# Down projection in unsplit float32 on two column tiles of TensorE, and a shorter last norm

## The chip, the cores and the metric

The kernel runs on all 8 NeuronCores of one Trainium2 chip (two dies of four cores). Each core computes 64 of the 512 tokens; the cores exchange nothing. The metric is the device time of the slowest core, in microseconds (us).

## What is computed

One decoder layer over 512 tokens of width 1024 in float32: a mixer of three branches (a chunked gated delta rule, a short gated convolution, a forgetting attention), its residual, then a convolutional gated MLP, its residual and a last RMSNorm. The change lies in the last two lines.

```python
def rmsnorm(x, g):
    y = x * lax.rsqrt(jnp.mean(x * x, axis=-1, keepdims=True) + EPS)
    return y * g

def conv_glu_ffn(xn, w_up, conv_ffn, w_down):     # D_MODEL 1024, D_FF 2816
    h = causal_dwconv(xn @ w_up, conv_ffn)        # 3 taps
    gate, up = jnp.split(h, 2, axis=-1)
    return (jax.nn.silu(gate) * up) @ w_down

h = h + hybrid_mixer(rmsnorm(h, norm1_g), ...)
h = h + conv_glu_ffn(rmsnorm(h, norm2_g), w_up, conv_ffn, w_down)
return rmsnorm(h, norm_f)
```

## The kernel before

It is written engine by engine, with hand-placed semaphores. Weights come from HBM as one stream, in halves of 1 MB (128 partitions x 2048 float32), fetched by SyncE's queue (`fetch`, L425) into nine ring buffers in a fixed order; a fetch waits until the half that held its buffer before is consumed (L392 to L396 for split weights, the count of finished up tiles for the up projection).

Three kinds of matmul matter here. In the mixer's projections both operands are split into a high and a low part of type float32r, and products of parts are added up in PSUM: ScalarE writes the high part of a piece of weights (`hi`, L937), VectorE or GpSimd subtracts it from the raw piece for the low part (`lo_first` L1303, `lo_second` L1310, L1191). In the three branch outputs (L529) and in the up projection (L901) the operands stay float32, and the profile then shows two MATMUL records, each with a weight load of its own, for each matmul of the program.

The MLP runs last. `up_tile` (L901) takes 22 hidden tiles one after the other, each one ring half: 16 float32 matmuls with a 128 x 128 block of weights as the stationary operand and the 66 tokens (64 of its own and two ahead of them), padded to 128, as the moving one. Two such tiles make one group of the hidden layer (one PSUM bank, `acc`); for each group VectorE multiplies by the row factor of the second norm (L1722), applies the three taps (`conv`), ScalarE takes the tanh (L1172), and VectorE forms the hidden values (`hidden`, L1738 to L1746) and splits them, high rows in columns 0 to 63 of `hT`, low rows in 64 to 127. So the down projection (L921, L922) has 128 stationary columns, and for each of the 22 hidden tiles it runs four matmuls of 512 moving columns: high and low part of the weights for each of the two halves of the 1024 outputs, into the banks `gb0` and `gb1`. Its weights are split as the mixer's are; the first 15 pieces have places of their own, and `EARLY_DOWN` says which of the later ones are split behind which group of the up projection. A low part is written over the raw ring buffer.

The tail: ScalarE and VectorE copy the two banks to `ysum` (L1181, L1756), TensorE adds the high and the low rows with a constant matrix (L926), VectorE adds the residual for each half on 66 partitions (L1759), ScalarE squares and sums each half (L1161), VectorE goes from the sum to the factor in 13 small steps (L1692, L1693, then `rsqrt`, L1318 to L1323), multiplies each half by factor and gain (L1764), and SyncE stores each half (L452).

## Time and profile before

| | us |
|---|---|
| the two runs (median) | 417.72 and 430.79 (424.26) |
| the profiled execution | 417.78 |
| its span, slowest core (core 1) | 416.0 |
| spans of the 8 cores | 412.8 to 416.0 |
| around the span | 1.8 |

All numbers of the trace are of core 1 of the profiled execution unless a core is named, in us from its first instruction. PE is TensorE's matmuls, PEld its weight loads, DVE VectorE, ACT ScalarE, POOL GpSimd, SP SyncE; L901 is line 901 of the kernel. A record of a matmul includes the time until its result has left the array, so records of a stream overlap, and the pace is the distance between their starts. A merged line of the timeline gives the start of the first and the time to the end of the last of its records.

### The profile page before, as it was taken

How to read it: one execution, taken by the hardware profiler on the slowest of the kernel's cores; microseconds unless marked ns; L12 is line 12 of the kernel's file. 1: busy time of each engine (PE TensorE's matmuls, PEld its weight loads, DVE VectorE, ACT ScalarE, POOL GpSimd, SP SyncE). 2: the span in 40 equal slices, each digit the busy share in tenths (PEclk: the TensorE clock that was granted, in tenths of full speed). 3: DMA queues.
4: the chain of work that ended last, by engine and by line, in shares of the span. 5: the costliest groups of instructions: out<-in, count | busy, mean ns of one | idle time of the engine just before them, and what ended most of it. 6: DMA issues, size and time to landing. Idle time of an engine off the chain costs nothing.

```text
span 416.0 us, 6228 instructions; the slowest of 8 cores (412.8 to 416.0 us)
## 1 busy us (share of the span) xinstructions
PE 390.4 (94%) x2260; PEld 317.8 (76%) x2260; DVE 284.1 (68%) x622; ACT 180.7 (43%) x370; POOL 128.1 (31%) x118
## 2 busy tenths in 40 slices
PE   8799999688999999999999899999999999999991
PEld 3585888577888888778888688844589999999860
DVE  2768899996457655888659975257734444489995
ACT  3813644432362436656776657305310000045761
POOL 0100013144744255778995887200000000000000
PEclk9989999999999999999999999999999999999997
DMA  8992522022253032874549576698798889888800
GB/s 196 339 343 72 217 88 101 0 102 101 102 202 102 0 103 102 262 287 168 196 151 288 202 269 215 227 316 296 260 305 284 288 299 299 302 299 295 281 36 25
DMA packets 13095, 83.41 MB, mean 201 GB/s; under 512 B 1542, under 2 KB 1798, under 8 KB 3594
## 3 DMA queue, kind: packets, MB, share of 16 engines
q1 hardware_dynamic: 13066, 83.02, 59.1%
q8 instruction: 18, 0.29, 0.3%
q14 instruction: 11, 0.09, 0.1%
HBM read 82.76 MB, written 0.26 MB: 200 GB/s over the span
## 4 chain that ended last, share of the span: by engine, by line
PE 66%; DVE 18%; POOL 6%; ACT 4%; issue 3%; DMA 2%; SPq 0%; DVEq 0%; ACTq 0%; POOLq 0%
PE acc L901 19%; PE acc L529 5%; PE acc L505 4%; PE acc L506 4%; PE acc L507 4%; DVE w_l L1303 3%; PE acc L475 3%; DVE cy L1355 3%; PE acc L476 3%; PE acc L477 3%; POOL w_l L1191 3%; PE gb L921 3%; PE gb L922 2%; DMA x_in<-xT_in 2%; PE gb L675 2%
## 5 line engine op out<-in xcount | busy, mean ns | idle before, releaser
L937 ACT CAST w_h<-ring 128x512 fp32r<-128x512 f32 x152 | 90.4, 618 | 67.5 <-PE acc L477 33.8
L1191 POOL TENSOR_TENSOR w_l<-ring,w_h 128x512 fp32r<-128x512 f32 x51 | 72.7, 1433 | 44.4 <-ACT w_h L937 44.2
L1303 DVE TENSOR_TENSOR w_l<-ring,w_h 128x512 fp32r<-128x512 f32 x68 | 60.3, 896 | 30.8 <-ACT w_h L937 30.6
L901 PE MATMUL acc<-r,ring 128*128 128x128 f32 x576 | 65.5, 275 | 0.0
L901 PEld LDWEIGHTS acc<-r,ring 128*128 128x128 f32 x576 | 64.9, 192 | 0.0
L475 PE MATMUL acc<-xg_h,w_h 128*128 128x512 f32 x112 | 47.4, 423 | 0.0
L476 PE MATMUL acc<-xg_l,w_h 128*128 128x512 f32 x112 | 44.2, 395 | 0.0
L477 PE MATMUL acc<-xg_h,w_l 128*128 128x512 f32 x112 | 44.0, 393 | 0.0
L505 PE MATMUL acc<-w_h,xw_h 128*128 128x512 f32 x96 | 42.9, 447 | 1.0 <-DVE w_l L1303 0.6
L506 PE MATMUL acc<-w_l,xw_h 128*128 128x512 f32 x96 | 38.0, 396 | 0.0
L507 PE MATMUL acc<-w_h,xw_l 128*128 128x512 f32 x96 | 37.9, 395 | 0.0
L1259 POOL TENSOR_TENSOR olev<-lt,msk 128x256 f32<-128x256 f32 x24 | 21.1, 882 | 25.3 <-DVE lt L1466 20.4
L1172 ACT ACTIVATE yth<-yc 128x128 f32<-128x128 f32 x11 | 3.4, 310 | 58.6 <-DVE yc L1731 58.6
L477 PEld LDWEIGHTS acc<-xg_h,w_l 128*128 128x128 f32 x112 | 21.3, 190 | 4.9
L475 PEld LDWEIGHTS acc<-xg_h,w_h 128*128 128x128 f32 x112 | 21.4, 191 | 3.8 <-issue 0.2
L476 PEld LDWEIGHTS acc<-xg_l,w_h 128*128 128x128 f32 x112 | 21.4, 191 | 3.7 <-issue 0.2
L1722 DVE TENSOR_TENSOR u_sb<-acc,rf_row 128x264 f32<-128x264 f32 x11 | 4.7, 429 | 27.0 <-PE acc L901 18.7
L505 PEld LDWEIGHTS acc<-w_h,xw_h 128*128 128x128 f32 x96 | 18.2, 189 | 5.0 <-issue 1.0
L507 PEld LDWEIGHTS acc<-w_h,xw_l 128*128 128x128 f32 x96 | 18.0, 188 | 4.4
L506 PEld LDWEIGHTS acc<-w_l,xw_h 128*128 128x128 f32 x96 | 18.2, 189 | 3.4 <-issue 1.0
L1355 DVE SCALAR_TENSOR_TENSOR cy<-yq,prm,cy 128x511 f32<-128x511 f32 (+2 forms) x24 | 17.9, 748 | 1.4 <-ACT cy L985 0.8
L675 PEld LDWEIGHTS gb<-xi,olev 128*128 128x128 f32 x96 | 14.2, 190 | 4.7 <-issue 3.0
(321 smaller groups left out, 731.2 us busy)
## 6 DMA issues: line engine op xcount, KB each, us to landing
ring<-wstream_in SPq DMA_DIRECT2D x64, 1024.0 KB, 5.5
rows_ring<-wstream_in SPq DMA_DIRECT2D x6, 1024.0 KB, 5.8
xw_ring<-wstream_in SPq DMA_DIRECT2D x4, 1024.0 KB, 6.7
x_in<-xT_in SPq DMA_DIRECT2D x4, 512.0 KB, 9.6
ring<-wstream_in SPq DMA_DIRECT2D x2, 512.0 KB, 8.3
msk<-masks_in SPq DMA_DIRECT2D x1, 832.0 KB, 8.4
xres<-xres_in SPq DMA_DIRECT2D x1, 264.0 KB
gf<-gf_in SPq DMA_DIRECT2D x1, 264.0 KB
```

Of the source, the lines that this page charges most:

```text
L475: pe.matmul(o, wh, xh, start=start, stop=False)
L476: pe.matmul(o, wh, xl, start=False, stop=False)
L477: return pe.matmul(o, wl, xh, start=False, stop=stop)
L505: pe.matmul(o, xh[:, k, :], h, start=k == 0, stop=False)
L506: pe.matmul(o, xh[:, k, :], l, start=False, stop=False)
L507: pe.matmul(o, xl[:, k, :], h, start=False, stop=k == KT - 1).then_inc(sig["w_used"], 1)
L675: mm = pe.matmul(gb[0][:, P * i:P * i + P], olev[lev % 2][:, i, :], interleaved(xi, lev, i), start=True, stop=True)
L901: mm = pe.matmul(acc[a % 2][:, c:c + P], w[:, at_w:at_w + P], r32[:, k * ROWS:k * ROWS + P], start=k == 0, stop=k == KT - 1)
L937: act.copy(high_of(p, hf), piece_raw(p, hf)).then_inc(sig["hi_ok"], 1)
L1191: pool.tensor_tensor(low_of(p, 1), piece_raw(p, 1), high_of(p, 1).bitcast(F32), ALU.subtract)\
L1303: dve.tensor_tensor(low_of(p, 0), piece_raw(p, 0), high_of(p, 0).bitcast(F32), ALU.subtract)\
L1355: return dve.scalar_tensor_tensor(out=y[:, back:n], in0=x[:, 0:n - back], scalar=tap, in1=y[:, back:n], op0=ALU.mult, op1=ALU.add)
```

## The change

The hidden values are no longer split: `hidden` writes them as float32, 64 columns per hidden tile. The weights of the down projection are no longer split either, and ScalarE and VectorE have no part in it. For each hidden tile TensorE runs two float32 matmuls with 64 stationary columns and 512 moving ones. The one for the first half of the outputs writes partitions 0 to 63 of the bank `gb0`, the one for the second half partitions 64 to 127 of the same bank.

The first eight of the eleven halves of down weights have places of their own (`down`) and are fetched during the up projection, each queued on SyncE behind the fetch of a named up half (`AHEAD_AFTER`); the first of them waits for the residual (`r32_ok`), and so does a copy of the residual, by two DMAs within SBUF, to the layout of the output (first half of the outputs on partitions 0 to 63, second half on 64 to 127). The gain is loaded in that layout too. TensorE waits for all eight halves ahead of its first down matmul. The last three go through the ring.

The last norm works on 128 partitions and 512 columns: one addition of the residual, one squaring with its sum, a matmul of one column that adds the sums of both halves (`both`), the product with the gain beside it, eight small steps on VectorE in place of 13, then VectorE scales the first half and ScalarE the second; SyncE stores the first, ScalarE issues the store of the second. VectorE builds `both` in two steps ahead of the diagonal for the second norm's row factor.

```diff
@@ -86,18 +86,21 @@
 for _n, _j in ((0, 0), (0, 1), (1, 0), (1, 1), (0, 2), (0, 3), (1, 2), (1, 3)):
     PIECE_O[_n].append(len(PIECES))
     PIECES.append((2 * (G_O + _n) + _j // 2, _j % 2 * KT * P))
-P_DN = len(PIECES)
-PIECES += [(2 * G_DN + k // 2, k % 2 * KT * P) for k in range(KF)]
-
-
-EARLY_DOWN = [()] * 7 + [(8, 9, 10), (11, 12, 13), (14, 15, 16), (17,)]
+
+
+AHEAD = 8
 HALVES = 2 * G_DN + KF // 2
+AHEAD_AFTER = [2 * G_UP + j for j in (8, 10, 12, 14, 16, 18, 20, 21)]
 
 
 
 MORE = {2 * G_C + RING + 1: RING + 2, 2 * G_BR + RING - 9: RING, 2 * G_O + RING - 4: RING + 1}
 BUFFER, BEFORE, _turn = [], [], [(s, None) for s in range(RING)]
 for _q in range(HALVES):
+    if 0 <= _q - 2 * G_DN < AHEAD:
+        BUFFER.append(None)
+        BEFORE.append(None)
+        continue
     _s, _b = (MORE[_q], None) if _q in MORE else _turn.pop(0)
     _turn.append((_s, _q))
     BUFFER.append(_s)
@@ -106,9 +109,8 @@
 DVE_LOW = [*range(A_FK + 3), *range(P_LATE, len(PIECES))]
 
 
-PLACE = [p % 2 if p < A_FK else (p - A_FK) % 3 for p in range(P_LATE)] + [n % 5 for n in range(P_DN - P_LATE)]
-PLACE_BEFORE = [max((v for v in range(p) if PLACE[v] == PLACE[p]), default=None) for p in range(P_DN)]
-DOWN_PLACES = 15
+PLACE = [p % 2 if p < A_FK else (p - A_FK) % 3 for p in range(P_LATE)] + [n % 5 for n in range(len(PIECES) - P_LATE)]
+PLACE_BEFORE = [max((v for v in range(p) if PLACE[v] == PLACE[p]), default=None) for p in range(len(PIECES))]
 UNITS = [a for a0 in (A_K, A_V, A_FK, A_FV) for a in range(a0, a0 + H)]
 
 C_ID, C_ONE, C_FOLD = 0, 1, 2
...
+        (xg_h, xg_l, tg, o_a, o_b, oaT, zs, scT, fxT, _, hT, dn6, dn7, _, ring9) = overlay(
...
-            [("hT", [P, KF, P], F32R), ("w_h5", [P, KT * P], F32R), ("w_l5", [P, KT * P], F32R),
-             ("w_x5", [P, KT * P], F32R), ("apart", [P, 2 * KT * T - (KF + 3 * KT) * P - HALF_GRP]), ("ring9", [P, HALF_GRP])],
...
+            [("hT", [P, KF, OWN]), ("dn6", [P, HALF_GRP]), ("dn7", [P, HALF_GRP]),
...
+        w_h, w_l, down = [list(t) for t in zip(*(overlay([(f"w_h{n}", [P, KT * P], F32R), (f"w_l{n}", [P, KT * P], F32R)],
+                                                         [(f"dn{n}", [P, HALF_GRP])]) for n in range(3)))]
...
+             ("both", [P, P])])
...
+        (x_sq, zx, xs, msk, fcr, amask, state, w_h3, w_h4, w_l3, w_l4, dn3, dn4) = overlay(
...
+            [("dn3", [P, HALF_GRP]), ("dn4", [P, HALF_GRP])])
...
+        (sq, cy0, yq0, cy1, yq1, dec, kb, lt, olev1, vn, xi, xt, olev0, _, at, r32, dn5) = overlay(
...
-        down_h = w_h + w_l + [w_h4, w_l4, w_h5, w_l5, w_x5]
+            [("r32", [P, KT * ROWS + PAD]), ("dn5", [P, HALF_GRP])])
...
+        down += [dn3, dn4, dn5, dn6, dn7]
...
@@ -436,7 +428,17 @@
             fetch(1)
             sp.dma_start(ws[:, :, :], w_small.rearrange("p (k c) -> p k c", c=NARROW)).then_inc(sig["ws_in"], 16)
             for q in range(2, HALVES):
+                if BUFFER[q] is None:
+                    continue
                 fetch(q)
+                if q in AHEAD_AFTER:
+                    i = AHEAD_AFTER.index(q)
+                    if i == 0:
+                        sp.wait_ge(sig["r32_ok"], 2)
+                        for n in range(2):
+                            sp.dma_start(res2[OWN * n:OWN * n + OWN, :], res[HALO:ROWS, n * GRP:(n + 1) * GRP]).then_inc(sig["gf_in"], 16)
+                    sp.dma_start(down[i][:, :], wstream[G_DN + i // 2, :, i % 2 * HALF_GRP:(i % 2 + 1) * HALF_GRP])\
+                      .then_inc(sig["ahead_in"], 16)
                 if q == 7:
                     sp.wait_ge(sig["rstat_mm"], 1)
                     sp.dma_start(msk[:, :, :], masks_d.rearrange("p (n c) -> p n c", c=P)).then_inc(sig["cst_in"], 16)
@@ -445,11 +447,10 @@
                 if q == 2 * G_O + 1:
                     sp.wait_ge(sig["ks_mm"], LAST)
                     sp.dma_start(xres[0:ROWS, :], xres_d).then_inc(sig["xres_in"], 16)
-                    sp.dma_start(gf[0:ROWS, :], gf_d).then_inc(sig["gf_in"], 16)
-            for hf in range(2):
-                c = slice(hf * GRP, (hf + 1) * GRP)
-                sp.wait_ge(sig["out_ok"], hf + 1)
-                sp.dma_start(out[:, c], res[HALO:ROWS, c]).then_inc(sig["out_st"], 16)
+                    for n in range(2):
+                        sp.dma_start(gf2[OWN * n:OWN * n + OWN, :], gf_d[0:OWN, n * GRP:(n + 1) * GRP]).then_inc(sig["gf_in"], 16)
+            sp.wait_ge(sig["out_ok"], 1)
+            sp.dma_start(out[:, 0:GRP], gf2[0:OWN, :]).then_inc(sig["out_st"], 16)
             sp.wait_ge(sig["out_st"], 32)
 
 
@@ -913,17 +914,20 @@
 
 
             for k in range(KF):
-                p = P_DN + k
                 pe.wait_ge(sig["hid_ok"], k // 2 + 1)
+                i = k // 2
+                if i >= AHEAD:
+                    landed(pe, 2 * G_DN + i)
+                elif k == 0:
+                    pe.wait_ge(sig["ahead_in"], 16 * AHEAD)
+                w = down[i] if i < AHEAD else ring[BUFFER[2 * G_DN + i]]
                 for n in range(2):
-                    split_ready(pe, p, n)
-                    o = gb[n][:, :]
-                    pe.matmul(o, hT[:, k, :], high_of(p, n), start=k == 0, stop=False)
-                    pe.matmul(o, hT[:, k, :], low_of(p, n), start=False, stop=k == KF - 1).then_inc(sig["w_used"], 1)
-
-            for n in range(2):
-                pe.wait_ge(sig[f"ysum{n}_ok"], 1)
-                pe.matmul(fb[n][0:ROWS, :], cst[:, C_FOLD, 0:ROWS], ysum[:, n, :], start=True, stop=True).then_inc(sig["fold_mm"], 1)
+                    at_w = (k % 2 * 2 + n) * GRP
+                    mm = pe.matmul(gb[0][OWN * n:OWN * n + OWN, :], hT[:, k, :], w[:, at_w:at_w + GRP], start=k == 0, stop=k == KF - 1)
+                mm.then_inc(sig["dn_mm"], 1)
+
+            pe.wait_ge(sig["rsq_ok"], 3)
+            pe.matmul(fb[0][:, 0:1], both[:, :], rst[:, 1, 0:1], start=True, stop=True).then_inc(sig["fold_mm"], 1)
...
@@ -1174,14 +1177,13 @@
 
             for g in range(N_UP):
                 u_tanh(g)
-                if EARLY_DOWN[g]:
-                    hi_late(EARLY_DOWN[g][0], EARLY_DOWN[g][-1] + 1)
-            hi_late(EARLY_DOWN[N_UP - 1][-1] + 1, len(PIECES) - P_LATE)
-            complete(act, A_DN)
-            act.copy(ysum[:, 0, :], gb[0][:, :]).then_inc(sig["ysum0_ok"], 1)
-            for n in range(2):
-                act.wait_ge(sig["y_ok"], n + 1)
-                squares(n, 1)
+            act.wait_ge(sig["y_ok"], 1)
+            act.activation(mg[:, 0:GRP], res2[:, :], ACT.Square, accum_out=rst[:, 1, 0:1]).then_inc(sig["rsq_ok"], 1)
+            act.wait_ge(sig["gain_ok"], 1)
+            act.wait_ge(sig["rsf_ok"], 1)
+            act.activation(gf2[OWN:, :], gf2[OWN:, :], ACT.Copy, scale=rst[OWN:, 1, 3:4]).then_inc(sig["outb_ok"], 1)
+            act.wait_ge(sig["outb_ok"], 1)
+            act.dma_start(out[:, GRP:], gf2[OWN:, :]).then_inc(sig["out_st"], 16)
 
...
-            row_factor(0)
+            row_factor()
+            for n in range(2):
+                link(dve.tensor_tensor(both[:, OWN * n:OWN * n + OWN], ident[:, 0:OWN], ident[:, OWN:], ALU.add))
             dve.tensor_scalar(rf_diag[0:ROWS, :], ident[0:ROWS, 0:ROWS], rst[0:ROWS, 0, 3:4], None, ALU.mult).then_inc(sig["rfd_ok"], 1)
...
@@ -1733,36 +1737,40 @@
             def hidden(g):
 
                 pair = yc[:, g % 2, :, :].rearrange("p (j two) t -> p j two t", two=2)
-                high = hT[:, 2 * g:2 * g + 2, 0:OWN]
                 dve.wait_ge(sig["uth_ok"], g + 1)
                 dve.scalar_tensor_tensor(out=ysg[:, g % 2, :, :], in0=yth[:, g % 2, :, :], scalar=1.0, in1=pair[:, :, 0, :],
                                          op0=ALU.add, op1=ALU.mult).then_inc(sig["usg_ok"], 1)
                 dve.wait_ge(sig["usg_ok"], g + 1)
-                dve.scalar_tensor_tensor(out=h32[:, g % 2, :, :], in0=ysg[:, g % 2, :, :], scalar=0.5, in1=pair[:, :, 1, :],
-                                         op0=ALU.mult, op1=ALU.mult).then_inc(sig["h32_ok"], 1)
-                dve.wait_ge(sig["h32_ok"], g + 1)
-                dve.tensor_copy(high, h32[:, g % 2, :, :]).then_inc(sig["hidh_ok"], 1)
-                dve.wait_ge(sig["hidh_ok"], g + 1)
-                dve.tensor_tensor(hT[:, 2 * g:2 * g + 2, OWN:], h32[:, g % 2, :, :], high.bitcast(F32), ALU.subtract)\
-                    .then_inc(sig["hid_ok"], 1)
+                dve.scalar_tensor_tensor(out=hT[:, 2 * g:2 * g + 2, :], in0=ysg[:, g % 2, :, :], scalar=0.5, in1=pair[:, :, 1, :],
+                                         op0=ALU.mult, op1=ALU.mult).then_inc(sig["hid_ok"], 1)
 
             for g in range(N_UP):
                 conv(g)
                 hidden(g)
-                for p in EARLY_DOWN[g]:
-                    lo_late(p, p + 1)
-            lo_late(EARLY_DOWN[N_UP - 1][-1] + 1, len(PIECES) - P_LATE)
-            complete(dve, A_DN + 1)
-            dve.tensor_copy(ysum[:, 1, :], gb[1][:, :]).then_inc(sig["ysum1_ok"], 1)
-            for n in range(2):
-                dve.wait_ge(sig["fold_mm"], n + 1)
-                dve.tensor_tensor(res[0:ROWS, half_of(n)], res[0:ROWS, half_of(n)], fb[n][0:ROWS, :], ALU.add).then_inc(sig["y_ok"], 1)
-            row_factor(1)
-            dve.wait_ge(sig["gf_in"], 16)
-            for n in range(2):
-                h = slice(n * GRP, (n + 1) * GRP)
-                dve.scalar_tensor_tensor(out=res[0:ROWS, h], in0=res[0:ROWS, h], scalar=rst[0:ROWS, 1, 3:4], in1=gf[0:ROWS, h],
-                                         op0=ALU.mult, op1=ALU.mult).then_inc(sig["out_ok"], 1)
+
+            dve.wait_ge(sig["gf_in"], 64)
+            dve.wait_ge(sig["dn_mm"], KF)
+            dve.tensor_tensor(res2[:, :], res2[:, :], gb[0][:, :], ALU.add).then_inc(sig["y_ok"], 1)
+            dve.wait_ge(sig["y_ok"], 1)
+
+            s_, f_, w_ = (rst[:, 1, j:j + 1] for j in (2, 3, 4))
+            scale = [(-2.0) ** (3 ** n // 2) for n in range(4)]
+            back = D ** 0.5 / scale[3]
+            dve.scalar_tensor_tensor(out=gf2[:, :], in0=res2[:, :], scalar=back, in1=gf2[:, :], op0=ALU.mult, op1=ALU.mult)\
+               .then_inc(sig["gain_ok"], 1)
+            dve.wait_ge(sig["gain_ok"], 1)
+            dve.wait_ge(sig["fold_mm"], 1)
+            link(dve.tensor_scalar(s_, fb[0][:, 0:1], D * EPS, None, ALU.add))
+            link(dve.tensor_scalar(f_.bitcast(I32), s_.bitcast(I32), -0.5, float(0x5F3759DF), ALU.mult, ALU.add))
+            for n in range(3):
+                link(dve.scalar_tensor_tensor(out=w_, in0=f_, scalar=s_, in1=f_, op0=ALU.mult, op1=ALU.mult))
+                end = dve.scalar_tensor_tensor(out=f_, in0=w_, scalar=3.0 * scale[n] ** 2, in1=f_, op0=ALU.subtract, op1=ALU.mult)
+                if n < 2:
+                    link(end)
+                else:
+                    end.then_inc(sig["rsf_ok"], 1)
+            dve.wait_ge(sig["rsf_ok"], 1)
+            dve.tensor_scalar(gf2[0:OWN, :], gf2[0:OWN, :], f_[0:OWN, :], None, ALU.mult).then_inc(sig["out_ok"], 1)
```

## Rows read from the trace of the kernel before

**Rows 1.** Spans and granted clocks, the slowest core and the dies.

```profile
core 1: 416.0 us, clock 0.991
...
die 1 (median of its cores): 413.9 us, clock 0.993
```

**Rows 2.** Chain that ended last, 290 to the end: start, us, what.

```profile
316.42 67.94 PE acc L901 x608
384.36 0.23 PE gb L921
...
405.85 1.95 PE fb L926 x4
...
411.74 0.75 DVE res L1764
```

**Rows 3.** Engines by stage (PE, PEld, DVE, ACT, POOL), then PE clock, DMA share, GB/s.

```profile
305.40:384.10 78.70, 78.70 (x707) 78.70 (x706) 45.74 (x131) 12.89 (x31) 0.00 (x0) 1.00 0.86 295
384.10:405.70 21.60, 21.60 (x91) 15.81 (x89) 20.28 (x39) 14.34 (x28) 0.00 (x0) 1.00 0.50 167
390.00:395.00 5.00, 5.00 (x23) 4.06 (x22) 5.00 (x9) 5.00 (x11) 0.00 (x0) 1.00 0.97 318
```

**Rows 4.** Timeline of PE, first and last matmul of the down projection.

```profile
384.12 0.47 PE L921 MATMUL gb<-w_h,hT 128*128 128x512 f32 x1
...
405.32 0.40 PE L922 MATMUL gb<-ring_r,hT 128*128 128x512 f32 x1
```

**Rows 5.** Timeline of PE, a branch output in float32, 512 columns.

```profile
268.97 7.03 PE L529 MATMUL acc<-ring,scT 128*128 128x512 f32 x16
```

**Rows 6.** The tile fb from 400 on: ns least/median/most, first and last start.

```profile
L926 PEld LDWEIGHTS fb<-ysum,cst x4: 134/136/138, 405.8 to 406.8; 128*66 128x66 f32 x4
L926 PE MATMUL fb<-ysum,cst x4: 592/592/645, 405.8 to 407.2; 128*66 128x512 f32 x4
```

**Rows 7.** Timeline of PEld: loads of 128 columns, then two of 66.

```profile
339.87 1.31 PEld L901 LDWEIGHTS acc<-r,ring 128*128 128x128 f32 x11
...
405.85 0.19 PEld L926 LDWEIGHTS fb<-ysum,cst 128*66 128x66 f32 x2 [0.57 <-ACT ysum L1181]
```

**Rows 8.** Timeline of all engines in the tail.

```profile
406.96 0.68 DVE L1759 TENSOR_TENSOR res<-res,fb 66x512 f32<-66x512 f32 x1 [0.51 <-PE fb L926]
407.68 0.63 ACT L1161 ACTIVATE mg<-res 66x512 f32<-66x512 f32 x1 [1.88 <-DVE res L1759]
...
409.29 0.15 DVE L1692 TENSOR_TENSOR rst<-rst 66x1 f32<-66x1 f32 x1 [0.79 <-ACT mg L1161]
...
411.74 1.41 DVE L1764 SCALAR_TENSOR_TENSOR res<-res,rst,gf 66x512 f32<-66x512 f32 x2
412.51 1.23 SPq L452 DMA_DIRECT2D out<-res  x2
```

**Rows 9.** Groups by form: count, busy us, mean ns, idle before.

```profile
L554 PE MATMUL fb<-cst,sq 128*128 128x1 f32 x32 | 4.1, 249 | 0.7 <-ACT sq L977 0.7
...
L985 ACT ACTIVATE cy<-yq,prm 128x512 f32<-128x512 f32 x8 | 5.8, 723 | 19.2 <-DVE yq L1363 19.2
...
L940 ACT ACT_TABLE_LOAD x1 | 1.3, 1283 | 0.7 <-PEq L1873 0.7
...
L1566 DVE TENSOR_SCALAR pr<-pr,fst 128x512 f32<-128x512 f32 x4 | 3.4, 843 | 0.1
```

**Rows 10.** Timeline of SyncE's queue: fetches in the up projection.

```profile
337.94 14.62 SPq L425 DMA_DIRECT2D ring<-wstream_in  x5
```

**Rows 11.** Stretches of cores 0, 3: columns as in rows 3.

```profile
12.00:30.00 18.00, 16.70 (x78) 12.82 (x77) 13.72 (x29) 9.14 (x14) 2.12 (x3) 1.00 1.00 322
...
305.00:340.00 35.00, 35.00 (x316) 35.00 (x315) 15.19 (x49) 1.45 (x5) 0.00 (x0) 1.00 0.95 289
```

**Rows 12.** Timeline of DVE and of ACT: the second norm's row factor.

```profile
308.24 0.25 DVE L1708 TENSOR_SCALAR rf_diag<-cst,rst 66x66 f32<-66x66 f32 x1
...
316.45 0.22 ACT L1167 COPY rf_row<-fb 128x66 f32<-128x66 f32 x1 [10.81 <-PE fb L906]
```

80 lines of the change are left out of this document (31 added, 49 removed).

## The prediction

> **What bounds the kernel now.** I first looked at the spans and clocks of all cores: the eight spans lie within 3.2 us of each other (the table of times), and TensorE's mean clock on the slowest core was 0.991 of full speed [rows 1]. So no core and no slow clock sets the time, and core 1 can stand for all. Next the chain that ended last: from 305.4 on it is TensorE without a gap, through the up projection (until 384.1), then through the down projection (until 405.7), and after that a chain of single steps, copy, fold, squares, small steps, scaling and store [rows 2]. The stage table says the same in other terms: PE is busy 78.7 of 78.7 us and then 21.6 of 21.6 us [rows 3]. Towards the end of the down projection DVE and ACT are busy 5.00 of 5 us as well, with the splitting of weights [rows 3], so that stage has three engines at their limit; to take the splitting away helps only if TensorE gets faster too.
>
> Three stretches therefore count: the down projection, 384.12 to 405.32 + 0.40 = 405.72 [rows 4], so 21.60 us; the tail, 405.72 to 416.0, so 10.28 us; and the fetches under the up projection, which has 295 GB/s already [rows 3]. Everything before 305.4 keeps its order: the turn of the ring buffers is the same up to the first down half, and the splits of mixer weights keep their engines.
>
> **Down projection, pace of one matmul.** Before: 88 records of 512 columns at 0.23 us from start to start [rows 2] while the splits keep up, so 20.5 us at 0.233, and about a microsecond of waits for splits at the end. After: 44 float32 matmuls, each two records, so again 88 records. A float32 record of 512 columns follows the one before by (7.03 - 0.59) / 15 = 0.43 us [rows 5, 6]. One after the other they would take 88 x 0.43 = 37.8 us. Only if the two column tiles work at the same time does the stage keep its length.
>
> **How far the two tiles overlap.** No row shows two column tiles at work, so this is bounded. The order of the program is: tile 0 first part, tile 0 second part, tile 1 first part, tile 1 second part (call them A1, A2, B1, B2), then the next hidden tile. A2 must follow A1 on its own tile; B1 can run beside A2, and the next A1 beside B2. So each 0.43 us slot holds two records at best, and a hidden tile takes two slots, 0.86 us, plus whatever is lost at the two changes from one tile to the other. What can be lost there is the weight load. In a stream of one tile, the load of the next weights begins when the matmul before it begins, and is hidden. B1's load stands behind A2 in the queue, so it begins when A2 begins and B1 can start only when its 64 columns are in. The nearest row: two loads of 66 columns span 0.19 us, one takes 0.136, so the second starts 0.055 us after the first; for 128 columns the distance is (1.31 - 0.19) / 10 = 0.112 us [rows 6, 7]. The cost per change lies between 0 (the load slips past the waiting matmul) and 0.136 (the full record of a load); I take 0.055, the row with nearly the same number of columns. A hidden tile then takes 2 x (0.43 + 0.055) = 0.97 us. From the first start to the last end: 21 x 0.97, plus 0.43 + 0.055 + 0.43 to the start of the last record, plus its 0.59 [rows 6] = 21.88 us, 0.28 us longer than before. With nothing lost it is 21 x 0.868 + 0.86 + 0.59 = 19.7 us (1.9 less); with 0.136 per change, 25.4 us (3.8 more).
>
> The Trainium skill has a rule on this: "TensorE: Matmul & The Clock Gate", in "Measured speedup vs the span model", gives the span of packed matmuls as one matmul and some 4 ns for each further tile. By that rule the stage would be the 19.7 us case, which is a rival below. The same section lists 2.38 times for three column tiles; estimated from this page, that leaves about a quarter of a matmul exposed over two changes, which is the side I lean to. No row of this trace decides it. The skill's "TensorEngine Tiling (Array Packing)", "Key Properties", says that a change of the tiling mode drains the array: here that is once into the stage and once out of it.
>
> **Start and end of the stage.** TensorE now waits for all eight prefetched halves and for the first hidden group. Hidden group 0 is ready some 60 us earlier. The last group is needed only at hidden tile 20, some 19 us in; its chain on DVE and ACT after the last up tile is now two steps shorter. DVE and ACT have nothing else there, so that cover is wide.
>
> **The fetches, what is queued past what.** Eight transfers of 1.05 MB move forward in time. On SyncE's queue the first stands behind a wait for the residual, at 305.4; the next fetch of an up half needs up tile 0 done at 309.0, so that wait delays nothing. An up tile takes 78.7 / 22 = 3.58 us [rows 3]; half n of the up projection is fetched when tile n - 9 is done, so half 21 at 352.2 [rows 10]. From 305.4 to half 21 the queue holds at most 1 transfer in flight, 13 up halves, 7 down halves and the residual's 0.26 MB: 22.3 MB. The rate when the queue is full: 318 GB/s on core 1 at a DMA share of 0.97 [rows 3], 322 on core 0 at a share of 1.00, and on core 3 in this very stage 289 at a share of 0.95, so 304 [rows 11]. At 318 half 21 lands at 375.5 and the eighth down half at 378.8; at 304 at 378.7 and 382.2. They are needed at 380.8 and at 384.1. So I cost the transfers at nothing, with 1.9 us of cover at the lower rate. The last three down halves follow within 10 us and are needed from 399 on.
>
> **The tail, step by step from the end of the last matmul.** Before 10.28 us. After:
> Addition of the residual, 128 x 512: 0.68 and 0.03 to start [rows 8] = 0.71.
> Squares and their sum: two of them took 409.29 - 407.68 = 1.61 [rows 8], so 0.80 and 0.03 = 0.83; sum 1.54.
> Fold of one column: two loads at 0.112 and a last record of 0.25 [rows 7, 9], with the two semaphores about 0.43; sum 1.97. DVE's product with the gain (two halves took 1.41 [rows 8], so one takes about 0.74) runs from 0.74 to 1.5 beside it and has 0.4 us of cover.
> Eight small steps: 13 took 411.74 - 409.29 = 2.45, so 0.188 each [rows 8], 1.53 in all; sum 3.50.
> Scaling: ScalarE with a factor per partition takes 0.72 for 512 columns, DVE's nearest row 0.84 [rows 9]; they run side by side on the two halves. I take 0.75; sum 4.25.
> Store: from the end of the last scaling (411.74 + 1.41 = 413.15) to 416.0 took 2.85 [rows 8]; sum 7.10.
> So the tail loses 3.2 us. Not in the trace: a store issued by ScalarE. It could save the second issue on SyncE's queue (half of 1.23 us [rows 8]), or cost a first use, for which the nearest row is the table load of 1.28 us [rows 9]. I take SyncE's own time, and -0.6 to +1.3 for the range.
>
> **Small parts.** The two steps for `both` (about 0.2 us each) come ahead of the diagonal, which was there at 308.5 and whose use by TensorE comes at 316.4 [rows 12]: hidden by 7.9 us. The shorter `hidden` frees DVE where TensorE sets the pace: nothing.
>
> **Sum.** +0.3 - 3.2 = -2.9 us. Against the profiled execution, 417.78: **414.9 us**. The profiled time is that of the faster of the two runs shown (417.72); the other, 430.79, pulls the median up to 424.26, and I forecast beside the faster.
>
> **Rivals.**
> (1) The tiles overlap fully: -1.9 - 3.2 = -5.1, 412.6 us. For it speaks that loads hide entirely in every stream of one tile here. Against it, that in those streams each load has a running matmul ahead of it and not a waiting one. Chance 0.20.
> (2) More is lost at a change than one load, up to 0.136: +3.8 - 3.2, 418.3 us. Chance 0.12.
> (3) The one on the other side: the tiles don't overlap at all in float32, the change not doing what it says. Place: the 44 matmuls. Price: 87 x 0.43 + 0.59 = 38.0 us for 21.6, so +16.4 - 3.2 = +13.2, **431.0 us**. It decides from 1.11 us per hidden tile on (the point at which the tail's gain is used up), and from 1.50 us on the kernel is slower by over 2%. For it speaks that a float32 matmul is two records in sequence, with no row of overlapping work; against it only that the two tiles share neither columns nor outputs. Chance 0.15.
> (4) The transfers come late: with eight cores asking for more, the rate stays at the 290 GB/s of this stage, half 21 lands at 382.3 and the eighth down half at 385.8, +1.7 us; at 276 GB/s it is some 5 us. Against it, the full-queue rows. 416.6 to 420. Chance 0.10.
> The forecast has 0.38; 0.05 is for what I don't see.
>
> **From cases to numbers.** Range 411 to 421: from rival 1 with the tail's -0.6 and some run-to-run spread, to rivals 2 and 4 with the tail's +1.3. It leaves out rival 3 and part of the unseen, 2 in 10. A measurement of this kernel can tell about 2% (8.4 us) from no change. Every case but rival 3 lies within 8.4 us: same 0.80. Slower, rival 3 and a little of 2 with 4: 0.17. Faster by over 8.4 us would need a gain that no case has: 0.03.
>
> **What would show it.** In the timeline of PE, the starts of the down records: distances in turn of 0.43 and 0.055 us (forecast), 0.43 and near 0 (rival 1), always 0.43 (rival 3); PE's stage of 21.9 us. ACT and DVE nearly idle in it. No idle time of PE before the last up tile or before the first down matmul, and the DMA share near 1 from 309 to 375. From the last down matmul to the end 7.1 us, with a fold record of 0.25 us and eight small steps. I am wrong if the distances show tiles taking turns, if the first down matmul waits for a DMA, or if the store from ScalarE's queue is what ends last by over a microsecond.

## The result and the profile after

The kernel after takes 412.23 us (median; 411.69 to 412.95) against 417.35 us (416.37 to 418.94) for the kernel before, which ran beside it. These figures, and the medians and ratios of the experiments below, are of runs in which neither die ran at a lower granted clock than the other; that leaves out one of 11 runs of the kernel after and three of 10 of the kernel before. The ratio is 0.9876, 95% interval 0.9858 to 0.9894, so 1.2% or about 5.2 us faster: clear of the noise, and under the 2% from which the prediction calls a kernel faster. It is inside the stated range (411 to 421) and beyond the forecast of 414.9; it is the time of rival 1 (412.6). The profiled execution has a span of 410.3 us on its slowest core, core 3 (before: 416.0 on core 1 [rows 1]).

The stage table of core 3 of the kernel after (PE, PEld, DVE, ACT, POOL, PE clock, DMA share, GB/s), in the same stages as [rows 3]:

```profile
304.90:383.80 78.90, 78.90 (x709) 78.78 (x707) 31.71 (x97) 3.57 (x13) 0.00 (x0) 1.00 0.99 342
383.80:402.90 19.10, 19.09 (x89) 6.22 (x88) 2.88 (x8) 0.31 (x1) 0.00 (x0) 1.00 0.01 5
```

The up projection is what it was, 78.9 us without a pause, while the queue now moves 342 GB/s instead of 295. The down projection takes 19.1 us instead of 21.6, and DVE and ACT, which were at their limit in it [rows 3], do 2.9 and 0.3 us of work there. The chain that ended last (start, us, what), to be held against [rows 2]:

```profile
383.86 19.06 PE gb L926 x88
403.01 0.70 DVE res L1753
403.73 0.73 ACT mg L1181 x2
404.51 0.40 PE fb L930 x2
```

The 88 records now stand as one piece. That the chain before has them singly is no sign of waits: two lines of its program, L921 and L922, take turns there. Its waits, about a microsecond, come near the end of the stage. How they run is seen best where the stage begins, in two narrow windows of the timeline of PE and of the weight loads:

```profile
383.79 0.65 PE L926 MATMUL gb<-dn,hT 128*64 128x512 f32 x2
383.79 0.20 PEld L926 LDWEIGHTS gb<-dn,hT 128*64 128x64 f32 x4
...
384.27 1.03 PE L926 MATMUL gb<-dn,hT 128*64 128x512 f32 x4
384.70 0.14 PEld L926 LDWEIGHTS gb<-dn,hT 128*64 128x64 f32 x2 [0.28 <-issue]
```

Two records end 0.65 us after the start of the first, where one alone takes 0.59 to 0.64, so they run side by side from the first pair on (the trace has their starts 0.007 us apart), and four take 1.03 = 0.43 + 0.60. So it goes to the end: 44 slots of 0.43 us. The loads, too, come two at a time, and no load is exposed but the first (0.05 us).

The tail (timeline of all engines), against [rows 8]:

```profile
403.01 0.69 DVE L1753 TENSOR_TENSOR res<-res,gb 128x512 f32<-128x512 f32 x1 [15.76 <-PE gb L926]
403.73 0.63 ACT L1181 ACTIVATE mg<-res 128x512 f32<-128x512 f32 x1 [17.13 <-DVE res L1753]
403.73 0.69 DVE L1759 SCALAR_TENSOR_TENSOR gf<-res,gf 128x512 f32<-128x512 f32 x1
...
404.51 0.38 PE L930 MATMUL fb<-rst,both 128*128 128x1 f32 x2 [1.62 <-ACT mg L1181]
405.00 0.16 DVE L1763 TENSOR_SCALAR rst<-fb 128x1 f32<-128x1 f32 x1 [0.58 <-PE fb L930]
...
405.83 0.22 DVE L1766 SCALAR_TENSOR_TENSOR rst<-rst 128x1 f32<-128x1 f32 x1
406.08 0.16 DVE L1767 SCALAR_TENSOR_TENSOR rst<-rst 128x1 f32<-128x1 f32 x1
...
406.73 0.48 DVE L1773 TENSOR_SCALAR gf<-gf,rst 64x512 f32<-64x512 f32 x1
406.78 0.72 ACT L1184 ACTIVATE gf<-gf,rst 64x512 f32<-64x512 f32 x1 [2.33 <-DVE rst L1767]
407.23 0.52 SPq L453 DMA_DIRECT2D out<-gf  x1
407.53 0.55 ACTq L1186 DMA_DIRECT2D out<-gf  x1
```

From the end of the last matmul (402.89) to the end it takes 7.4 us instead of 10.28. The product with the gain (403.73 to 404.42) is over before the sums are folded, and the eight small steps take 405.00 to 406.73. ScalarE's part of the scaling ends last (407.50), and its store is issued and landed in 2.8 us, as SyncE's was.

### The profile page after: what moved, and what is told of

Same layout as the page of the kernel before. It is cut to its first block, busy times and chain, and to the rows that moved or that the text cites. A ratio compares the mean times of both kernels' runs of the same rounds, so it can differ in the third digit from the quotient of the medians.

```text
span 410.3 us, 6053 instructions; the slowest of 8 cores (407.7 to 410.3 us)
## 1 busy us (share of the span) xinstructions
PE 387.7 (94%) x2258; PEld 309.5 (75%) x2258; DVE 252.3 (61%) x551; ACT 157.4 (38%) x324; POOL 128.7 (31%) x118
## 4 chain that ended last, share of the span: by engine, by line
PE 73%; DVE 17%; ACT 4%; issue 3%; DMA 2%; SPq 0%; ACTq 0%; DVEq 0%
PE acc L902 19%; PE acc L506 5%; PE acc L507 5%; PE acc L508 5%; PE acc L530 5%; PE gb L926 5%; PE acc L476 4%; PE acc L477 3%; PE acc L478 3%; DVE w_l L1305 3%; DVE cy L1357 3%; PE gb L676 2%; PE gb L693 2%; DMA x_in<-xT_in 2%; PE gb L691 2%
## 5 line engine op out<-in xcount | busy, mean ns | idle before, releaser
L941 ACT CAST w_h<-ring 128x512 fp32r<-128x512 f32 x136 | 81.7, 620 | 68.3 <-PE acc L478 36.0
L1305 DVE TENSOR_TENSOR w_l<-ring,w_h 128x512 fp32r<-128x512 f32 x68 | 62.0, 920 | 29.1 <-ACT w_h L941 28.9
L478 PEld LDWEIGHTS acc<-xg_h,w_l 128*128 128x128 f32 x112 | 21.6, 193 | 5.0
```

The source lines that it names most:

```text
L478: return pe.matmul(o, wl, xh, start=False, stop=stop)
L941: act.copy(high_of(p, hf), piece_raw(p, hf)).then_inc(sig["hi_ok"], 1)
L1305: dve.tensor_tensor(low_of(p, 0), piece_raw(p, 0), high_of(p, 0).bitcast(F32), ALU.subtract)\
```

## The experiments

Each kernel ran beside the kernel before. Ratios have a 95% interval; where no ratio is given, there is one timed run, and the profile carries the verdict.

| run | what | us | ratio to before |
|---|---|---|---|
| after | | 412.23 | 0.9876 (0.9858 to 0.9894) |
| e1 | order of the two halves: runs of 2 hidden tiles | 411.65 | |
| e5 | runs of 6 | 419.81 | |
| e2 | runs of 22 | 429.95 | |
| e3 | both halves on column tile 0 | 431.46 | |
| e4 | all down halves fetched at once, early | 418.38 | |
| e6 | new layout, old norm steps | 413.17 | 0.9892 (0.9875 to 0.9909) |
| e7 | old layout, new norm steps | 417.07 | 0.9990 (0.9978 to 1.0001) |
| e8 | up projection on two tiles | 408.01 | 0.9791 (0.9764 to 0.9818) |
| e9 | as e8, up halves fetched first | 410.89 | 0.9841 (0.9807 to 0.9875) |
| e10 | as e9, half of each up tile on two tiles | 401.39 | 0.9622 (0.9589 to 0.9654) |
| e11 | as e9, every second up tile; scaling on VectorE | 398.96 | 0.9576 (0.9550 to 0.9602) |
| e12 | as e9, late up halves fetched by a quarter | 395.77 | |

### The overlap: e1, e2, e5, e3

e1, e2 and e5 change only the order in which the down matmuls are issued.

```diff
-            for k in range(KF):
-                ...
-                for n in range(2):
+            BLOCK = 2                        # e1; 6 in e5, 22 in e2
+            for k0 in range(0, KF, BLOCK):
+                for n in range(2):
+                    for k in range(k0, min(k0 + BLOCK, KF)):
                     ...
```

e1, expected:

> The order of the down matmuls is changed and nothing else: two hidden tiles for the first half of the outputs (column tile 0), then the same two for the second half (column tile 1), and so on. The kernel after shows the records of the down stage starting two at a time, 0.007 us apart, every 0.43 us, from the first pair on, though the program has both records of tile 0 ahead of those of tile 1. Theory L (look-ahead: each column tile takes its own next matmul from some way down the queue): nothing changes, 44 slots of 0.43 us, the stage stays at 19.1 us and the time at the kernel after's. Theory N (neighbours only: records start in order, and only the last record of one tile and the first of the other share a slot): 21 changes of tile in 88 records leave 67 slots, 28.8 us and some, 9.8 us longer than after. The forecast's version of N adds 0.055 us per change.

e2, expected:

> As before, but all 22 matmuls of the first half of the outputs come first, then the 22 of the second. Each run is 88 instructions long (a weight load and a matmul for each record). Theory N: one change of tile, 87 slots of 0.43 us, stage 37.6 us, 18.5 us longer than after. Theory L with a window of W instructions: tile 1 begins when its first instruction is within W of the oldest unfinished one, and the stage has 88 - W/2 slots: 37.8 us for a small W, 24 us for a W of 64, 19 us if there is no bound. In either case this prices the overlap: without it the kernel after would be slower than the kernel before by about 13 us.

In e1 nothing changed: from its chain

```profile
383.27 19.10 PE gb L929 x88
```

In e2 the same 88 records took 17 us more:

```profile
384.49 36.27 PE gb L929 x88
```

36.27 us are 84 slots of 0.43, the last of them as long as a record (0.59), so four slots held two records. The timeline of PE on core 3 shows which. `dn` are the first down halves, `ring` the last three; at 401.65 the second half of the outputs begins again with `dn`, while the first half is still at its last records in `ring`:

```profile
400.78 1.45 PE L929 MATMUL gb<-ring,hT 128*64 128x512 f32 x3
401.65 0.64 PE L929 MATMUL gb<-dn,hT 128*64 128x512 f32 x1
402.07 0.59 PE L929 MATMUL gb<-ring,hT 128*64 128x512 f32 x1
402.13 0.59 PE L929 MATMUL gb<-dn,hT 128*64 128x512 f32 x1
```

In the program every `ring` matmul of the first half stands ahead of this `dn`. So a record of column tile 1 started ahead of records of column tile 0 that precede it. In this run the order of starts holds within a column tile and not between the two, and a look-ahead of five records of the program, the running one included, gives its 84 slots. The Trainium skill states under "TensorE: Matmul & The Clock Gate", "The mechanism", that matmuls start and end in the order of the program; for the starts of two column tiles these rows say otherwise, and the measurement decides. Theory N fell, in the forecast's version as well. e5 is an order for which a window of five records differs clearly from one of four or six:

> Runs of six hidden tiles (12 records) on column tile 0, then the same six on column tile 1. The two earlier orders fit a window of five records of the program, the running one included: e2 (44 records in a run) took 84 slots of 0.43 us, e1 (4 records in a run) 44. Stepping through this order with a window of five gives 60 slots, so a stage of 26.0 us, 6.9 us longer than after; with a window of four 67 slots (28.9 us), of six 55 (23.8 us), of eight 49 (21.3 us).

Its stage in the chain:

```profile
384.32 26.30 PE gb L929 x88
```

26.3 us against 26.0 for five, 23.8 for six and 28.9 for four. The trace has the 88 starts in exactly 60 slots, four shared ones at a time, as a window of five gives. Seven of the distances, one for each change of run, are 0.49 us and not 0.43: the tile that starts afresh has its load exposed, and this is the 0.3 us over 26.0. With the order of the kernel after, or with runs of two, a window of five is never the limit, and a load is exposed only once.

e3 takes the second column tile away and keeps the order. The second half of the outputs goes to a bank of its own, and VectorE adds the residual in two steps of 64 partitions:

```diff
-                    mm = pe.matmul(gb[0][OWN * n:OWN * n + OWN, :], hT[:, k, :], ...
+                    mm = pe.matmul(gb[n][0:OWN, :], hT[:, k, :], ...
```

> The order of after, but both halves of the outputs are computed on column tile 0 (PSUM partitions 0 to 63 of two banks), and VectorE adds the residual in two steps of 64 partitions. If the overlap comes from the two column tiles, the records start one after the other every 0.43 us: stage 88 x 0.43 + 0.16 = 38.0 us, tail 0.7 us longer for the second addition, in all +19.6 us on after. If two independent banks were enough for an overlap, the stage would stay at 19.1 us.

```profile
383.62 37.92 PE gb L926 x88
```

Two banks alone give no overlap: it comes with the second column tile, and it is worth 18.8 us in the stage. Without it the change would have made the kernel slower, at 431.5 us, 0.5 us from what rival 3 said.

### The fetches: e4

```diff
-                if q in AHEAD_AFTER:
-                    i = AHEAD_AFTER.index(q)
-                    ...
+                if q == AHEAD_AFTER[0]:
+                    ...                      # wait for the residual and copy it, as before
+                    for i in range(AHEAD):
+                        sp.dma_start(down[i][:, :], ...).then_inc(sig["ahead_in"], 16)
```

> All eight down halves are queued at once, at 305.4, ahead of the fetches of up halves 9 to 21. Theory A (a full queue moves 340 GB/s, as the kernel after shows from 309 to 375, 3.08 us per half): up half 9 is the tenth transfer from 305.4 and lands at about 336.9, needed at 337.1, later ones have more room: no wait, the time of after within 0.5 us. Theory B (318 GB/s, the rate of the forecast, 3.3 us per half): up half 9 lands at 339.2 and TensorE waits some 2 us there, 2 us slower than after.

418.38 us, worse than either theory; cores ended between 408.9 and 416.6 us. TensorE waited for up half 9 on all eight, for 1.2 to 4.0 us. On core 5, the slowest, the timeline of PE and the stage table show

```profile
340.78 5.49 PE L901 MATMUL acc<-r,ring 128*128 128x128 f32 x24 [3.37 <-DMA ring<-wstream_in]
```
```profile
338.00:345.00 7.00, 4.22 (x20) 4.22 (x21) 0.00 (x0) 0.00 (x0) 0.00 (x0) 0.60 0.99 330
```

Two things were missed. The first is when a half lands. Up half 9 was there at 340.7, though by the bytes moved (330 GB/s) its turn was up some 3 us earlier. The trace has sixteen landings for it, from 337.4 to 340.7, and the DMA share stays at 0.99 meanwhile: in a full queue the transfers behind it were already being moved, so a half comes later than a count of bytes says. On the other cores the sixteen are spread over 1.8 to 3.4 us.

The second is the clock. The wait of 3.4 us was followed by a granted clock at half its level (1.2 GHz): 24 records took 5.49 us where they take about 2.8, and the up projection of core 5 became 6.2 us longer in all. Cores 1, 3, 4 and 6 waited 1.2 to 1.7 us and had 1.00 from 340 to 345; cores 0, 2, 5 and 7 waited 2.5 to 4.0 us and had 0.50 to 0.71. The kernel after has cover against both: on core 3 its up half 21 lands at 373.5 and is needed at 380.3. The 1.9 us of cover that the prediction had at its lower rate would have been little.

### The tail: e6, e7

e6 keeps the layout of after (128 partitions, one bank, one addition, one square, fold of one column) and takes back the norm: 12 steps, one product on VectorE, both stores by SyncE. e7 keeps the kernel before, its splits, copies and folds, and takes the new norm.

```diff
 # e6, on the kernel after
-            dve.scalar_tensor_tensor(out=gf2[:, :], in0=res2[:, :], scalar=back, in1=gf2[:, :], ...)
-            ...                               # eight steps, VectorE and ScalarE scale a half each
+            link(dve.tensor_scalar(s_, fb[0][:, 0:1], 1.0 / D, EPS, ALU.mult, ALU.add))
+            rsqrt(f_, s_, w_, sig["rsf_ok"])
+            dve.scalar_tensor_tensor(out=gf2[:, :], in0=res2[:, :], scalar=f_, in1=gf2[:, :], ...)
```

```diff
 # e7, on the kernel before
-            row_factor(1)
-            ...
+            for n in range(2):
+                dve.scalar_tensor_tensor(out=gf[0:ROWS, half_of(n)], in0=res[0:ROWS, half_of(n)], scalar=..., in1=gf[0:ROWS, half_of(n)], ...)
+            ...                               # the eight steps
+            dve.tensor_scalar(gf[0:ROWS, 0:GRP], gf[0:ROWS, 0:GRP], f_, None, ALU.mult)   # ScalarE: the second half
```

> The kernel after with its layout on 128 partitions, but the norm's steps as in the kernel before: sum times 1 / 1024 plus epsilon, then the old run of 11 steps (12 in place of eight), then one product of residual, factor and gain for all 128 partitions on VectorE, both stores by SyncE. Expected against after: four steps more, and the old steps at 0.19 us each instead of 0.22, so 12 x 0.19 - 1.73 = +0.55 us; one product at 0.70 in place of ScalarE's 0.72 and a wait, 0; the second store issued 0.5 us after the first, +0.4 us. In all +1 us on after (413.2 us), tail 8.4 us.

> The kernel before with its split down projection, its copies, its folds and its 66 partitions, but with the eight small steps in place of 13, the product with the gain ahead of the factor, ScalarE scaling and storing the second half. Expected against before: steps 1.7 in place of 2.45 us, the scaling 0.72 in place of 1.41 us, so 1.4 us less (415.1 us), tail 8.9 us. If instead the product with the gain (two of 0.74 us after the second addition) ends after the sums of squares, part is lost: it ends at 408.5 + 1.5 = 410.0 and the sums are there at 409.3, so 0.7 us are lost and the gain is 0.7 us.

e6 came out as expected: from the end of the last matmul (402.8) to the end of the slowest core (411.3) it takes 8.5 us, 1.1 more than after. e7 gained 0.1%, not to be told from nothing. Its timeline shows why:

```profile
406.72 1.29 DVE L1766 SCALAR_TENSOR_TENSOR gf<-res,gf 66x512 f32<-66x512 f32 x2
407.18 0.18 ACT L1159 ACTIVATION_READ_ACCUMULATOR mg<-res 66x1 f32 x1
408.04 0.15 DVE L1773 SCALAR_TENSOR_TENSOR rst<-rst 66x1 f32<-66x1 f32 x1
```

The sums of squares are there at 407.36, but on 66 partitions the product with the gain is two instructions and ends at 408.01, and only then do the small steps start. The cover that the prediction named (0.4 us) exists only in the new layout. Of the 2.9 us that the tail lost, 1.8 belong to the layout and 1.1 to the norm's steps on top of it; without the layout the steps bring 0.3 us in the profile (9.96 for 10.28).

### Two tiles in the up projection: e8 to e12

The down stage shows loads of 64 columns on two tiles side by side, and the up projection was bound by the distance of its loads (0.112 us [rows 7]) with 128 columns each. e8 gives it two tiles:

```diff
-                        at_w = (j * KT + k) * P
-                        mm = pe.matmul(acc[a % 2][:, c:c + P], w[:, at_w:at_w + P], r32[:, k * ROWS:k * ROWS + P], ...)
+                        for n in range(2):
+                            at_w = (j * KT + k) * P + OWN * n
+                            mm = pe.matmul(acc[a % 2][OWN * n:OWN * n + OWN, c:c + ROWS], w[:, at_w:at_w + OWN],
+                                           r32[:, k * ROWS:(k + 1) * ROWS], ...)
```

> The kernel after with the up projection on two column tiles as well: each block of 128 hidden rows as two stationary blocks of 64 columns, one per tile, against the 66 tokens without padding; order and places of the fetches unchanged. In the up projection a record of 128 stationary and 128 moving columns takes 0.112 us, the distance of its weight loads. In the down stage of after the loads of the two tiles (64 columns each) start 0.006 us apart and the next pair 0.055 us later. Theory P (both loads and both matmuls side by side): a pair of records every 0.057 us, 32 pairs, 1.8 us per up tile in place of 3.58; then the weights are the bound: up half 21 is the 22nd transfer from 305 at 3.08 us, lands near 375, stage of up and down some 7 us shorter than after, 405 us. Theory Q (the loads of two tiles take turns, or each record costs its own issue of 0.05 us and more): 0.11 us per pair or more, no gain, 412 us or slower.

Two up tiles of core 1 of e11 (below) show the pace that theory P gave, in its chain:

```profile
342.78 2.02 PE acc L907 x64
344.80 3.77 PE acc L905 x32
```

64 records on two tiles in 2.02 us, 32 on one in 3.77, the change between them included. Yet e8 reached 408.0, not 405. The waits of its core 5 from 304 to 380, and its timeline of PE:

```profile
PE acc L903 <- issue: 21.7, 10, 3.2
```
```profile
329.38 3.21 PE L903 MATMUL acc<-r,ring 128*64 128x66 f32 x102
335.27 5.56 PE L903 MATMUL acc<-r,ring 128*64 128x66 f32 x127 [2.69 <-issue]
342.19 2.85 PE L903 MATMUL acc<-r,ring 128*64 128x66 f32 x90 [1.36 <-issue]
```

Ten waits that nothing in the profile ends, 128 records apart, that is 256 instructions, as each record has a load of its own. The DMA page for 305 to 380 counts, for after and for e8 (queue, kind: packets, MB, share):

```profile
q8 instruction: 5, 0.08, 0.6%
```
```profile
q8 instruction: 10, 0.16, 0.8%
```

Ten transfers of 16 KB of instructions, with the weights' queue at a share of 1.00. The granted clock falls too, which it doesn't in the kernel after. The stage tables of cores 0 and 2 (columns as in [rows 3]):

```profile
305.00:380.00 75.00, 53.38 (x1344) 50.41 (x1340) 31.71 (x90) 3.46 (x12) 0.00 (x0) 0.86 1.00 339
```
```profile
305.00:380.00 75.00, 47.42 (x1353) 44.47 (x1350) 31.97 (x91) 3.37 (x12) 0.00 (x0) 0.95 1.00 341
```

But the clock doesn't set the pace: core 0, with 0.86, waits 21.6 us in this way and core 2, with 0.95, 27.6, and the two get through as many records and have spans of 403.7 and 403.8 us. e9 and e10 test whether these or the order of the weights set the pace. e9 fetches all up halves first and waits for each down half alone; e10 is e9 with the first 128 hidden rows of each up tile on one tile and the second on two.

```diff
+                        if j == 0:
+                            mm = pe.matmul(acc[a % 2][:, c:c + P], w[:, at_w:at_w + P], r32[:, k * ROWS:k * ROWS + P], ...)
+                        for n in range(2 * j):
+                            mm = pe.matmul(acc[a % 2][OWN * n:OWN * n + OWN, c:c + ROWS], ...)
```

> As e8 (up projection on two tiles), but all up halves are fetched ahead of the down halves, and TensorE waits for each down half by itself in place of all eight. In e8 TensorE stood still for about 2.5 us after every 128 records of the up projection (256 instructions, one instruction transfer of 16 KB), put down to nothing that the profile shows, while 10 instruction transfers shared a full DMA queue; 11 such blocks of about 6.8 us make 75 us. Theory I (the instruction transfers behind the weight transfers set the pace): the up projection still takes about 72 to 75 us, the down halves are all there by its end, the down stage 19.1 us, time as e8's, 408 to 409 us. Theory W (the order and the joint wait of the weights were the bound): the up projection ends with its last half at about 350, the down stage with the last transfer at about 381, time about 393 us.

> As e9, but in each up tile the first 128 hidden rows are computed the old way (one tile, 128 stationary columns, 16 records of 0.112 us) and the second 128 on two column tiles (32 records in 16 pairs of 0.058 us): 2.72 us and 96 instructions per up tile. Theory I: an instruction block of 256 lasts 7.2 us of work, about as long as its transfer takes, so the waits nearly go: up projection 60 to 66 us, then the down stage as its halves land or 19.1 us, time 394 to 400 us, 9 us or more under e9. Theory W: the up projection is bound by TensorE's own 60 us, time about 393 us, no better than e9.

In time e9 brought nothing over e8; their intervals overlap. Its up projection ended at 373 to 377 us on the eight cores, near what theory I gives and far from the 350 of theory W. But the comparison with e8 has a disturbance in it: in the profiled execution all eight cores of e9 show a granted clock of 0.81, between the two levels, in the down stage, which takes 23.1 to 24.4 us in place of 19.1. Core 0, its chain and a stage of it:

```profile
377.38 23.96 PE gb L930 x88
```
```profile
382.00:401.00 19.00, 19.00 (x74) 7.72 (x70) 0.00 (x0) 0.00 (x0) 0.00 (x0) 0.81 0.15 60
```

By this stage alone e9 lost 4 to 5 us, so how it would stand beside e8 at the full clock isn't shown. Why the clock is there is open; no other profile here has this value.

e10 gained 16 us on before. With fewer instructions and slower matmuls TensorE doesn't wait in the up projection; its timeline on core 3:

```profile
335.47 2.05 PE L905 MATMUL acc<-r,ring 128*128 128x128 f32 x16
337.45 1.16 PE L907 MATMUL acc<-r,ring 128*64 128x66 f32 x32
```

That is 3.07 us per up tile, 0.35 us over the 2.72 expected, which the changes between one tile and two seem to cost (e11 bears it out), and so 401.4 us is over the 394 to 400 expected. e12 was the direct test, with the same instructions as e9 and less in the queue; it leaves out three quarters of the weights of up halves 9 to 21.

> As e9, but of the up halves 9 to 21 only the first quarter is fetched (the rest of each buffer keeps older weights, so the output is not the reference's; every instruction of TensorE is the same). The last up half is fetched when up tile 12 is done, near 329 us, and only then do the eight whole down halves follow. Theory I (an instruction transfer waits behind a full queue of weights): until about 329 the queue is nearly empty, TensorE has no waits put down to nothing and an up tile takes 1.85 to 1.9 us; from 330 on, with the queue full again, the waits of 2 to 3 us after every 128 records come back. Theory J (the instructions themselves, 256 in 3.7 us, are more than TensorE's queue can be given, whatever the other transfers do): the waits stand after every 128 records from 311 on, before 329 as after it.

Stages of core 1 of e12 (columns as above), then its timeline of PE:

```profile
310.00:320.00 10.00, 10.00 (x344) 9.98 (x341) 8.56 (x26) 0.93 (x3) 0.00 (x0) 1.00 0.47 144
...
340.00:350.00 10.00, 5.02 (x162) 4.75 (x159) 2.87 (x8) 0.31 (x1) 0.00 (x0) 1.00 0.98 320
```
```profile
317.68 6.90 PE L906 MATMUL acc<-r,ring 128*64 128x66 f32 x229
324.84 2.85 PE L906 MATMUL acc<-r,ring 128*64 128x66 f32 x90 [0.26 <-issue]
...
335.50 0.98 PE L906 MATMUL acc<-r,ring 128*64 128x66 f32 x27 [2.94 <-issue]
...
350.32 5.50 PE L906 MATMUL acc<-r,ring 128*64 128x66 f32 x128 [3.88 <-issue]
```

With the queue half empty, 344 records in 10 us and no wait over 0.3 us; with the down halves in the queue (from 328) the waits are back, 1.4 to 3.9 us. On the other seven cores the waits that end between 314 and 328 are of 0.2 to 0.5 us. Ahead of that cores 3 and 5 had one of 1.0 and 2.15 us, behind queues still at a share of 0.92 (306 to 309) and 0.97 (309 to 311). Theory I holds.

e11 halves the number of changes between one and two tiles, and moves ScalarE's part of the scaling to VectorE:

```diff
-                        if j == 0:
+                        if kf % 2 == 0:
...
-            dve.tensor_scalar(gf2[0:OWN, :], gf2[0:OWN, :], f_[0:OWN, :], None, ALU.mult)
+            dve.tensor_scalar(gf2[:, :], gf2[:, :], f_, None, ALU.mult)     # ScalarE only issues its store
```

> As e10, but every second up tile as a whole on two column tiles instead of half of each, and the last scaling for all 128 partitions by VectorE (0.48 us on 64 partitions in the kernel after, beside ScalarE's 0.72), the two stores then issued at once by SyncE and ScalarE. In e10 TensorE never waits and an up tile takes 3.07 us, 0.35 us of it over 1.79 + 0.93, put down to the two changes between one and two tiles. Half as many changes: (3.58 + 1.85 + 0.35) / 2 = 2.9 us or less per up tile, up projection 60 to 64 us in place of 67.6. The transfers of e10 end near 386, and the last down half then needs 2.3 us: down stage ends at 388.5 in place of 391.2, so 2.7 us less, and 0.3 us less in the tail: about 398.7 us. If instruction transfers set the pace again (256 instructions in 7.2 us on average, but 3.7 us within a two-tile pair of tiles), TensorE waits and the time is that of e10, 401.7, or more.

398.96 us, 4.2% under the kernel before and 3% under the kernel after. One up tile of each kind now takes 2.02 + 3.77 us, 0.36 more than 1.85 + 3.58, the same for two changes as in e10. TensorE is no longer what sets the end: on all eight cores the chain has the landing of the last down half in it, on core 1 so:

```profile
352.88 34.09 DMA ring<-wstream_in
387.10 1.95 PE gb L932 x8
```

From here on a faster TensorE gains nothing in the MLP unless the weights come sooner. The last scaling on 128 partitions takes no longer than on 64:

```profile
392.86 0.49 DVE L1776 TENSOR_SCALAR gf<-gf,rst 128x512 f32<-128x512 f32 x1
393.38 0.52 SPq L455 DMA_DIRECT2D out<-gf  x1
393.38 0.56 ACTq L1189 DMA_DIRECT2D out<-gf  x1
```

## Why the prediction came out as it did

**The bound and the three stretches.** Right: the chain, the stage and the tail were the places where the time changed, and nothing before 304.9 did.

**Pace of a float32 record, 0.43 us.** Right (0.429). The change of the tiling mode at the start of the stage, which the prediction cites, cost little: the first down record starts 0.20 us after the last one of the up projection, where the pace is 0.11.

**How far the tiles overlap.** The step that missed. The prediction said that "B1's load stands behind A2 in the queue, so it begins when A2 begins", and took 0.055 us per change of tile and 21.9 us for the stage. The runs show that B1 doesn't stand behind A2: each column tile takes its own next record from a window of about five records (e2, e5), so B1 starts with A1, a load is exposed once (0.05 us) and not at every change, and the stage has 44 slots, 19.1 us. The term was +0.3 us and measured -2.5. The size of an exposed load was right: 0.06 us at each of the seven changes of e5. Rival 1 had the mechanism nearly, but it still let B1 start with A2, so its stage is 0.6 us too long (19.7); its tail is 0.3 us too short, and that its total (412.6) comes within 0.4 us is partly luck. The Trainium skill has under "TensorE: Matmul & The Clock Gate", "Measured speedup vs the span model", that tiles in different parts of the array span the time of one matmul and a few ns more for each further tile; the trace agrees, with 0.007 us between the two.

**Transfers at nothing.** Right, with a higher rate than assumed, 342 GB/s instead of 318, and up half 21 there at 373.5 instead of 375.5. The count of bytes as a landing time was too simple, which e4 shows, and the price of losing the cover was more than the wait on the four cores of e4 whose clock fell after it.

**The tail.** Forecast -3.2, measured -2.9. Each step was sized within 0.1 us but two. The eight steps took 1.73 us for 1.53, since three of them (L1766, the same column twice with another column as factor) take 0.22 us where the others take 0.16. The addition began 0.12 us after the last record had ended, for which the prediction had 0.03. A store issued by ScalarE takes what SyncE's takes.

**Rivals.** Rival 3's price was right to 0.5 us (e3: 431.5 for 431.0), but its condition, two halves without overlap, didn't arise in the kernel after. Rivals 2 and 4 didn't come: no load exposed at the changes, no wait for a transfer.

The forecast time, 414.9, is 2.7 us over the measured 412.2. The missed step accounts for 2.8 us of too high a forecast, and the tail for 0.3 us of too low a one. The 0.2 us left are no more than the cores and runs differ by.

## What to carry to other kernels

When two column tiles share a stage, issue their matmuls in turn, or in runs of at most two matmuls of two records: the overlap was then full (e1), with runs of six partly and with runs of 22 almost wholly lost. A stream bound by the loads of 128 columns ran nearly twice as fast on two tiles of 64, but with twice the instructions, so look at how long 256 of them last against their transfer behind a full DMA queue, and mix both forms if that is too short. Ahead of shortening a norm's small steps, see what else must be over by then: here the layout paid, and the steps only on top of it.

## What the runs showed of the chip that was not expected

Records of the two column tiles start out of the program's order, within about five records (e2: 401.65 ahead of 402.07; e5: 60 slots). A full weight queue delays TensorE's instructions: waits of 1.4 to 3.9 us after every 256 instructions at a DMA share of 0.98, at most 0.3 us at 0.47 (e12, core 1). After waits of 2.5 to 4.0 us for weights four cores had a granted clock of 0.50 to 0.71 from 340 to 345, after waits of 1.2 to 1.7 us the other four kept 1.00 (e4). In one run the clock stood at 0.81 on all eight cores through the down stage, and that cost 4 to 5 us (e9). A half of 1 MB lands over 1.8 to 3.4 us when the queue is full (e4). And VectorE scales 128 x 512 float32 in 0.49 us with one factor per partition (e11), where a product of two such tiles takes 0.69.
